# One tile's second choice added by VectorE, and the first tokens loaded and transposed among the modulation chunks

### What is the reference?

```python
def ada_modulation(cond, w_ada, b_ada):
    m = jax.nn.silu(cond) @ w_ada + b_ada
    return [t[:, None, :] for t in jnp.split(m, 6, axis=-1)]

def modulate(x, g, shift, scale):
    return rmsnorm(x, g) * (1 + scale) + shift

# per layer (DEPTH = 2)
sh1, sc1, g1, sh2, sc2, g2 = ada_modulation(c, w_ada[l], b_ada[l])
mix = mixing_latent(modulate(xs, norm1[l], sh1, sc1), ...)
xs = xs + g1 * mix
xs = xs + g2 * moe_ffn(modulate(xs, norm2[l], sh2, sc2), ...)   # 16 experts, two chosen per token
...
y_sample = rmsnorm(xs, norm_f)
```

### Which lines change?

`BOTH_ON_PE` becomes a list of tiles for each layer: in layer 1, tile 0 now has only its first choice on TensorE, and VectorE adds the second, as one `scalar_tensor_tensor` and a multiplication in place of one multiplication. At the head the load of token tile 0 is issued before the fourth modulation chunk and not after the eighth; VectorE normalises it before it works on the modulation; TensorE transposes it before the eighth chunk's products.

```diff
--- before.py
+++ after.py
@@ -253,7 +253,7 @@
 X13 = [1, 3]
 X2 = [0, 5]
 AHEAD = KD
-BOTH_ON_PE = [0, TT]
+BOTH_ON_PE = [[], [1, 2, 3, 4]]
 NARROW_ORDER = [[0, 1, 2, 3], [1, 2, 0, 3]]
 EDGES = [0, NE - 1]
 
@@ -672,8 +672,9 @@
                 sp.dma_start(x[:, t, :], A["x_all"][t * P:(t + 1) * P, :]).then_inc(x_in[t], 16)
 
             for k in range(KD):
+                if k == 3:
+                    tokens_in(0)
                 sp.dma_start(first[k], ada_rows(0, k)).then_inc(first_in[k], 16)
-            tokens_in(0)
             done = sp.alloc_register("experts_loaded")
             turns = sp.alloc_register("turns_loaded")
             sp.reg_mov(turns, 0)
@@ -1071,9 +1072,20 @@
                                      start=(k == ks[0]), stop=(k == ks[-1]), skip_group_check=True)
                     ins.then_inc(psum_full, 1)
 
+                def first_columns(l, turn):
+
+                    out = place(l, ("hT", 0))
+                    pe.wait_ge(head_rows, turn * TT + 1)
+                    for k in range(KD):
+                        ins = tr(out[:, k * P:(k + 1) * P], xn[:, 0, k * P:(k + 1) * P], ident)
+                    ins.then_inc(head_columns, 1)
+
                 if l == 0:
                     out = acquire(pe, 0, ("ada", 0))
                     for k in range(KD):
+                        if k == KD - 1:
+                            pe.wait_ge(ident_in, 16)
+                            first_columns(0, 0)
                         pe.wait_ge(first_in[k], 16)
                         w = first[k].rearrange("p (j n) -> p j n", j=4)
                         for j in range(4):
@@ -1082,7 +1094,6 @@
                         ins.then_inc(first_used, 1)
                     pe.wait_ge(first_used, KD)
                     pe.sem_inc(psum_full, 1)
-                    pe.wait_ge(ident_in, 16)
                     copied(pe, 0, ("ada", 0))
                     out = acquire(pe, 0, ("modT", 0))
                     for i in range(4):
@@ -1099,14 +1110,6 @@
                         ins = tr(out[:, k * P:(k + 1) * P], xn[:, t, k * P:(k + 1) * P], ident)
                     ins.then_inc(psum_full, 1)
 
-                def first_columns(l, turn):
-
-                    out = place(l, ("hT", 0))
-                    pe.wait_ge(head_rows, turn * TT + 1)
-                    for k in range(KD):
-                        ins = tr(out[:, k * P:(k + 1) * P], xn[:, 0, k * P:(k + 1) * P], ident)
-                    ins.then_inc(head_columns, 1)
-
                 def narrow_low(t):
 
                     out = acquire(pe, l, ("pN", t))
@@ -1123,8 +1126,6 @@
                                  start=(k == 0), stop=(k == KD - 1))
                     ins.then_inc(psum_full, 1)
 
-                if l == 0:
-                    first_columns(0, 0)
                 pe.wait_ge(head_copied, pe.snap(turns, min_val=0, max_val=10) * 2 + 2)
                 pe.sem_inc(psum_full, 1)
                 out = acquire(pe, l, ("pN", 0))
@@ -1647,7 +1648,7 @@
                     pe.wait_ge(yg_in[t], base * 2 + 32)
                     pe.wait_ge(diag_ready, turn + 1)
                     lo = combine_at(l, t)
-                    last = int(t < BOTH_ON_PE[l])
+                    last = int(t in BOTH_ON_PE[l])
                     for a, y_a in enumerate((y_1st[t], y_2nd[:, t, :])[:last + 1]):
                         for n in range(2):
                             ins = mm(ps[:, lo + n * BANK:lo + (n + 1) * BANK], gate_diag[:, a * TT + t, :],
@@ -2114,11 +2115,10 @@
                     ins.then_inc(bank_of(l_in, ("modT", l_of)), 1)
 
                 if l == 0:
+                    head_row(1, 0)
                     modulation_rows(0, 0)
                     modulation_columns(0, 0)
                     copied(dve, 0, ("modT", 0))
-                if l == 0:
-                    head_row(1, 0)
                     first_columns(0, 1)
                     head_row(2, 1)
                 dve.sem_inc(bank_of(l, ("hT", 0)), 1)
@@ -2715,7 +2715,7 @@
                             y_t = y_2nd[:, t, :]
                             lo = combine_at(l, t)
                             dve.wait_ge(combine_full, turn * TT + (t + 1))
-                            if t < BOTH_ON_PE[l]:
+                            if t in BOTH_ON_PE[l]:
                                 V(y_t, ps[:, lo:lo + D], rows[:, 0, t // TL, :], ALU.mult).then_inc(combine_read, 1)
                                 dve.sem_inc(seconds_in, 1)
                                 dve.wait_ge(combine_read, turn * TT + (CREDIT + t + 1))
```

### What does the profiler show before the change?

One profiled execution on the slowest core, in us unless ns is written; L12 is line 12 of the kernel. 1 busy time (PEld: TensorE's weight loads), 2 busy tenths in 40 slices (PEclk: granted clock), 3 DMA queues, 4 the chain that ended last, 5 costly groups with the idle time before them and its releaser, 6 DMA issues.

```text
span 1205.0 us, 13470 instructions
## 1 busy us (share of the span) xinstructions
PE 1126.4 (93%) x4268; PEld 601.6 (50%) x4268; DVE 517.9 (43%) x1241; ACT 282.5 (23%) x657; POOL 235.1 (20%) x312
## 2 busy tenths in 40 slices
PE   4899999899999899999899999989899979999996
PEld 0455767455444444454345576654544434444442
DVE  0225454666236443342361535467623643343326
ACT  0321121566011111111151112145601111111111
POOL 1544100311123200000262610032112230000022
PEclk9799999999999999999999999999999989999998
DMA  9859441785405899999667752178300499999954
GB/s 344 320 136 376 152 177 39 285 351 198 175 0 191 324 371 361 368 370 358 247 261 232 293 201 72 35 267 344 123 18 1 176 333 340 362 379 358 360 180 194
DMA packets 63556, 291.40 MB, mean 242 GB/s; under 512 B 9696, under 2 KB 10848, under 8 KB 47568
## 3 DMA queue, kind: packets, MB, share of 16 engines
q1 hardware_dynamic: 33344, 190.87, 42.8%
q0 software_dynamic: 22960, 79.00, 18.9%
q10 hardware_dynamic: 7200, 20.87, 4.4%
HBM read 240.31 MB, written 56.98 MB: 247 GB/s over the span
## 4 chain that ended last, share of the span: by engine, by line
PE 84%; DMA 5%; DVE 4%; issue 2%; POOL 2%; ACT 1%; SPq 0%; POOLq 0%; ACTq 0%; DVEq 0%; PEldq 0%
PE ps L1601 17%; PE ps L1155 13%; PE ps L1456 11%; PE ps L1620 9%; PE ps L1122 5%; PE ps L1115 4%; PE ps L1390 3%; PE ps L1421 2%; PE ps L1401 2%; PE ps L1070 2%; PE ps L1590 2%; DMA arena<-in_w_ada 2%; PE ps L1653 2%; PE ps L1642 1%; PE ps L1142 1%
## 5 line engine op out<-in xcount | busy, mean ns | idle before, releaser
L1601 PE MATMUL ps<-arena 128*128 128x512 f32 x512 | 227.1, 597 | 3.6 <-DVE arena L2642 3.5
L1601 PEld LDWEIGHTS ps<-arena 128*128 128x128 f32 x512 | 97.5, 191 | 126.6 <-issue 122.0
L1155 PE MATMUL ps<-arena 128*128 128x320 f32 x560 | 156.7, 432 | 0.0
L1456 PE MATMUL ps<-arena 128*128 128x512 f32 x320 | 140.4, 594 | 2.4 <-issue 2.4
L1155 PEld LDWEIGHTS ps<-arena 128*128 128x128 f32 x560 | 105.0, 190 | 42.6 <-issue 1.0
L1620 PE MATMUL ps<-arena 128*128 128x512 f32 x256 | 115.4, 594 | 3.6 <-issue 3.6
L2642 DVE COPY arena<-ps 128x512 f32<-128x512 f32 x32 | 22.1, 692 | 217.8 <-PE ps L1590 217.8
L1456 PEld LDWEIGHTS ps<-arena 128*128 128x128 f32 x320 | 59.5, 190 | 74.7 <-issue 74.7
L1620 PEld LDWEIGHTS ps<-arena 128*128 128x128 f32 x256 | 46.1, 190 | 50.4 <-issue 50.4
L1015 POOL DMA_DIRECT2D arena<-expert_in x28 | 14.9, 533 | 265.5 <-PE ps L1590 265.2
L1956 ACT ACTIVATE arena<-ps 128x256 f32<-128x256 f32 x32 | 12.3, 384 | 189.7 <-PE ps L1601 189.7
(11 more groups left out here) (314 smaller groups left out, 1552.4 us busy)
## 6 DMA issues: line engine op xcount, KB each, us to landing
arena<-in_w SPq DMA_DIRECT2D x96, 1024.0 KB, 9.3
arena<-in_w_ada SPq DMA_DIRECT2D x48, 1024.0 KB, 7.0
expert_in<-arena POOLq DMA_DIRECT2D x2, 8192.0 KB, 31.7
expert_out<-arena ACTq DMA_DIRECT2D x30, 512.0 KB, 8.0
arena<-expert_in POOLq DMA_DIRECT2D x28, 512.0 KB, 10.3
arena<-in_w_t SPq DMA_DIRECT2D x10, 1024.0 KB, 14.6
arena<-in_w_out SPq DMA_DIRECT2D x8, 1024.0 KB, 5.9
arena<-mod_rows POOLq DMA_DIRECT2D x16, 512.0 KB, 9.9
```

Source lines behind the costliest of these rows:

```text
L1155: ins = mm(out[:, 0:HALF], lhs[:, k, :], rhs[:, k, :], start=(first and k == 0), stop=(last and k == 3), skip_group_check=True)
L1456: ins = mm(out[:, n * 512:(n + 1) * 512], yT[:, k, t * P:(t + 1) * P], w[k // 2][:, k % 2, n * 512:(n + 1) * 512], start=(k == 0), stop=(k ...
L1601: ins = mm(out, hsT[b][:, k, :], w[:, k, :], start=(k == 0), stop=(k == KD - 1))
```

### How long did it take before?

| | before |
|---|---|
| median of 3 executions | 1209.4 us (1208.4 to 1212.86) |
| the profiled execution's own time | 1206.68 us |
| its span in the profile | 1205.0 us |
| granted TensorE clock, mean | 0.985 |
| TensorE busy | 1126.4 us (93%) |
| VectorE busy | 517.9 us (43%) |
| chain that ended last | TensorE 84%, DMA 5%, VectorE 4% |

### What happened to the run time?

Run time stayed within half a per cent, down by 0.37%.

| | before | after |
|---|---|---|
| median | 1209.4 us (9 executions, 1206.61 to 1212.86) | 1204.47 us (9 executions, 1201.41 to 1209.24) |
| ratio | | 0.9963, 95% interval 0.9948 to 0.9979 |
| the profiled execution's own time | 1206.68 us | 1206.57 us |
| its span | 1205.0 us | 1204.9 us |
| granted TensorE clock in it, mean | 0.985 | 0.987 |

The ratio stands for 4.5 us less, between 2.5 and 6.3. The two spans differ by 0.1 us only: single executions of either kernel lie some 6 to 8 us apart, and the profiled one of before was among its fastest while that of after was its third slowest. So the spans can't say what the change is worth; the stretches that it touches can.

The account below looks back on a forecast made before the run. TensorE was taken to bound the kernel nearly everywhere (93% busy). Head -2.85 + 1.25 = -1.6 us and combine 0.4 us less summed to -2.0 us, giving 1207.4 us, range 1204.5 to 1209.6.

Parts of the forecast that it names:

- only the head would count, and the combine next to nothing: Whole kernel: the head was to give -1.6 us and the last combine 0.4 us less.
- Combine, minus 0.4 us: Layer 1's last combine: dropping tile 0's second choice saves TensorE 1.7 us, mostly spent waiting for tile 1's gathered rows.
- VectorE's extra operation: Last combine, tile 0: one more VectorE operation of 1.22 us costs nothing, since tile 1 isn't ready before 1179.5 us.
- The last modulation chunk 1.25 us later: Head: the token tile, loaded earlier, takes about 1.25 us of the queue and delays the last chunk by that.
- The normalisation and the transposes of the first tokens taken off the chain, minus 2.85 us: Head: normalisation (0.76 us), eight transposes (1.99 us) and small gaps move ahead of the last chunk, saving about 2.85 us.
- the 1.6 us of the forecast: Head's net gain: 2.85 us saved less 1.25 us for the later last chunk, -1.6 us.
- everything between should shift unchanged: Between the head and the last combine: everything should shift unchanged, with no gain or loss of its own.

Follow-up runs that it names:

- the two filled heads: Spare transposes in every wait of the head: old order, against the kernel before, ratio 0.9975; new order, against the changed kernel, 0.9952 of the kernel before.

### Why was the prediction right in direction and too small in size?

The kernel became 4.5 us faster (ratio 0.9963, interval 0.9948 to 0.9979; 2.5 to 6.3 us); 2.0 us had been forecast, and the median of 1204.47 us stands at the very edge of the range given, 1204.5 to 1209.6. The gain comes from the head, and about two thirds of it from TensorE's clock, which the forecast had left out. The direction was forecast for a cause that turned out to be the smaller one, and that the range reached as far as the measured time is in part luck.

- **That only the head would count, and the combine next to nothing: right.** With the head's part alone the kernel took 4.7 us less than before (ratio 0.9961, 0.9941 to 0.9981). With the combine's part alone it was not faster (1.001, 0.9991 to 1.0029).
- **Combine, minus 0.4 us: right in mechanism, still too much.** TensorE was to save 1.7 us of passes and wait for the gathered rows of tile 1. It did: it made four passes fewer, stood still for 1.28 us, as the rows landed no sooner than before (the weight load that waits for them ran at 1176.30 us, 1176.11 before), and the end of the trace moved by 0.08 us against the combine's start. VectorE's extra operation cost nothing, as forecast.
- **The last modulation chunk 1.25 us later: about right.** It came 1.64 us later in the two traces of the kernels before and after, and 1.1 to 1.7 us over all traces with the new order (30.14 to 30.58 us against 28.92 to 29.00).
- **The normalisation and the transposes of the first tokens taken off the chain, minus 2.85 us: mis-sized.** The 1.99 us for the transposes was read from a stretch whose granted clock was 0.50. At full clock the same eight took 1.11 us. With the clock held up by spare transposes in both orders, the old order spent 2.53 us between the end of the modulation's columns and the transposed tokens (32.16 to 34.69 us), and the last chunk came 1.58 us later in the new order (29.00 to 30.58). That leaves 0.95 us, and the second tile's projection did start 0.97 us earlier (49.02 against 49.99), not the 1.6 us of the forecast. Of the 2.53 us, 0.61 were a wait that does not show at half clock: the token tile, last in the queue, had landed at 30.2 us, and VectorE stood waiting for the factor that GpSimd works out from it.
- **The missing term: the clock.** The sum counted each step at the length that the trace gave it and took everything behind the head to shift unchanged. But in the old head TensorE waits three times behind the last chunk, for 1.0 to 1.8 us each, works 1.1 to 2.0 us in between, and is at half clock when the projection begins: the first two products took 1.73 us, and 0.94 with the change. With nothing reordered and only spare transposes in the head's waits, the granted clock stayed at 1.00 from 26 to 46 us, the second tile's projection started 3.8 us earlier (49.99 against 53.76), and the kernel took 3.0 us less (ratio 0.9975, 0.9963 to 0.9987; 1.6 to 4.5 us). The clock is the main cause of the measured outcome, 3.0 of 4.5 us. It is no matter of single traces: on one chip the mean granted clock was 0.9883 over ten executions with the head's part alone and 0.9845 over 35 of the kernel before. As an estimate, that difference times the 1205 us of the span is 4.6 us of work at full clock, an upper bound, as a part of it falls into waits; the mean does not say in which stretch the clock was lost.
- **That everything between should shift unchanged: so in the medians, not in single traces.** Between the kernel before and the changed one the lead was 4.76 us at the second tile's projection and still 4.76 us in layer 1, at 785 us. Then that execution lost most of it: a stretch that the change doesn't touch took 96.94 us and not 93.96, because the clock fell again there. Other traces changed their lead earlier: with the head's part alone it was 5.17 us at the second tile's projection and 3.07 at 785 us, with only spare transposes added to the old head 3.77 and 5.28. Over eight traces the layer 1 stretch took between 93.76 and 96.94 us, with the long and the short values among old heads and new ones, so this loss can't be laid on the change. The medians kept the gain.

The Trainium skill, in TensorE: Matmul & The Clock Gate, section What's actually happening, says that the array's clock has just two ratios, half and full, and that a monitor chooses by how busy TensorE has lately been. The traces agree: the granted clock was 0.50 or 1.00, with values between only where a stretch held a change, and work that nobody reads moved it from 0.66 to 1.00 over 26 to 46 us.

What stays open is why the new head keeps the clock. A first theory was that the transposes do it by standing in the last wait ahead of the eighth chunk. It fell from both sides. Moved three chunks earlier they left the time at a ratio of 0.9965, like the change, though the one trace of it had a fall; and eight spare transposes in that same wait of the old head gave nothing (0.9998, 0.998 to 1.0016). What the new orders share is fewer waits between the last chunk and the projection, two in place of three. That this is the reason was not tried by itself, and it can't be enough alone: the trace with the transposes three chunks earlier has the two waits as well, and its clock fell at 33 us. Nor is the reordering's own share settled. At a held clock the traces give 1.0 us; the times of the two filled heads differ by 2.1 us in the mean, with an interval of 0.3 to 3.9.

### What carries over to other kernels?

Before you add up durations of TensorE from a trace, look at the granted clock of their stretch: what was measured at 0.50 can be almost twice as long as it need be (the eight transposes took 1.99 and 1.11 us), and whatever shortens or fills the engine's waits ahead of a long run of products can win more there than the steps that it removes. Check the granted clock against the length of equal instructions: at the start of the kernel before the view gave 1.00, and eight products took 1.94 us, their length at 0.50, and not 1.06. When work is taken from an engine in front of a wait on a transfer, the gain ends where the transfer lands. And where single executions scatter by more than the change is worth, compare fixed points close behind the change, in more than one trace, and take the total from the medians.

### What did the runs show of the hardware?

- The clock fell at 28.8 us although no wait of TensorE since 20 us had been longer than 1.4 us, with 1.1 to 1.9 us of work between the waits, and it stayed at half until 42.5 us.
- The view's 1.00 ahead of the first fall is no measured full clock: eight equal products took 1.94 us at 21 us under a shown 1.00, 1.06 us at 26 us under a shown 1.00, and 1.94 us at 29 us under a shown 0.50.
- Where the clock fell was not fixed: with the same old head it fell at 28.8 us in one trace and at 34.1 us in another, and the second tile's projection came at 53.76 and 52.69 us.
- Useless work paid for itself: 112 spare transposes on TensorE, in waits, made the kernel 3.0 us faster. With spare transposes in every wait a chunk's products took 1.18 us at 12 us and 1.06 at 16 us; without them they still took 1.94 at 21 us. So here the spare transposes brought the clock up earlier.
